# The two halves of the last weight tile issued from two engines' DMA queues

## The diff under test

`landed` moves out of SyncE's block so that both engines can use it. SyncE issues half 0 of the last tile only. ScalarE, after its last table load, waits for the same load to land that SyncE waits for, and issues half 1 on its own queue. Tiles, bytes, places and TensorE's waits are as before.

```diff
@@ -531,6 +531,14 @@
+        def landed(kind, t):
+            if kind == "mem":
+                return memt_loaded, 16
+            if kind == "pair":
+                pair, _, _, count = RING[kind, t]
+                return stream_loaded[pair], 16 * count
+            return loaded(kind, t)
+
@@ -566,14 +574,6 @@
-            def landed(kind, t):
...
@@ -585,8 +585,7 @@
                 elif kind == "last":
-                    for i in range(2):
-                        sp.dma_start(last_half(i), last_tile[i]).then_inc(last_loaded[i], 16)
+                    sp.dma_start(last_half(0), last_tile[0]).then_inc(last_loaded[0], 16)
                 else:
                     load(kind, t)
             sp.wait_ge(y_ready, 1)
@@ -1174,6 +1173,8 @@
                 if s < 2:
                     read_row(s)
             fn(scrap[:, :], ident[:, 0:1], ACT.Sqrt)
+            act.wait_ge(*landed(*LOADS[-1 - LATE_AHEAD]))
+            act.dma_start(last_half(1), last_tile[1]).then_inc(last_loaded[1], 16)
             act.wait_ge(both_ready, 1)
```

## The program it belongs to

```python
def reference(x, mem, ...):
    ...
        # 1. mixer: RG-LRU branch and short-convolution branch, merged
        x = layer_norm(DN_ALPHA * x + merged @ w_mix_out[l], ln1_g[l], ln1_b[l])
        ...
        # 2. cross-attention into 256 memory tokens
        x = layer_norm(DN_ALPHA * x + att @ w_xo[l], ln2_g[l], ln2_b[l])
        # 3. gated ConvFFN
        gate = causal_dwconv(x @ w_ffn_gate[l], ffn_conv_w[l]) + ffn_conv_b[l]
        ffn = (jax.nn.gelu(gate) * (x @ w_ffn_up[l])) @ w_ffn_down[l]
        x = layer_norm(DN_ALPHA * x + ffn, ln3_g[l], ln3_b[l])
    return x
```

## Where the time went without the edit

| | |
|---|---|
| time, median of 3 (lowest, highest) | 319.66 us (317.85, 319.76) |
| profiled execution: time, span of the slowest core | 318.14 us, 316.3 us |
| PE, PEld busy | 294.3 us (93%), 245.1 us (77%) |
| DVE, ACT busy | 142.5 us (45%), 130.5 us (41%) |
| HBM read | 100.79 MB |
| weight queue (q1), share of 16 DMA engines | 95.5% |

### Its profile

One profiled execution on the slowest core, in us unless ns is written; L12 is line 12 of the kernel. 1 busy time (PEld: TensorE's weight loads), 2 busy tenths in 40 slices (PEclk: granted clock), 3 DMA queues, 4 the chain that ended last, 5 costly groups with the idle time before them and its releaser, 6 DMA issues.

```text
span 316.3 us, 10172 instructions; the slowest of 8 cores (314.8 to 316.3 us)
## 1 busy us (share of the span) xinstructions
PE 294.3 (93%) x4590; PEld 245.1 (77%) x4590; DVE 142.5 (45%) x301; ACT 130.5 (41%) x243; POOL 12.7 (4%) x42
## 2 busy tenths in 40 slices
PE   7798999999999988999999797999999999997783
PEld 7588888888888876999999797999967568655351
DVE  2667366879779767711462244101624121220203
ACT  3633765777778476700171143102235131230230
POOL 0043000000000000000110000000300000000000
PEclk9999999999999997999999998899999999999999
DMA  7999999999999999999999999999999999999991
GB/s 191 306 329 327 328 339 307 308 335 329 328 347 319 348 324 352 316 355 326 324 348 343 328 338 329 351 331 325 331 334 341 324 326 335 343 335 325 333 347 52
DMA packets 16606, 101.70 MB, mean 321 GB/s; under 512 B 1842, under 2 KB 2226, under 8 KB 6067
## 3 DMA queue, kind: packets, MB, share of 16 engines
q1 hardware_dynamic: 16416, 100.92, 95.5%
q10 hardware_dynamic: 148, 0.14, 0.1%
HBM read 100.79 MB, written 0.26 MB: 319 GB/s over the span
## 4 chain that ended last, share of the span: by engine, by line
DMA 88%; SPq 9%; PE 1%; issue 1%; DVE 1%; DVEq 0%
DMA ring<-in_stream 62%; DMA over_mem<-in_stream 11%; DMA more<-in_stream 9%; SPq L562 7%; DMA mem_t<-in_memt 3%; DMA more<-in_single 2%; SPq L559 1%; SPq L567 1%; PE ps L904 1%; SPq L583 0%; DVE dev L1501 0%; DVE dev L1509 0%; DVE stats L1492 0%; PE ps L944 0%; DVEq L228 0%
## 5 line engine op out<-in xcount | busy, mean ns | idle before, releaser
L610 PEld LDWEIGHTS ps<-xw,ring 128*64 128x64 f32 x1536 | 46.9, 137 | 6.3 <-issue 5.2
L610 PE MATMUL ps<-xw,ring 128*64 128x68 f32 x1536 | 49.2, 224 | 1.1 <-DMA ring<-in_single 0.9
L610 PE MATMUL ps<-act,ring 128*64 128x68 f32 x1344 | 47.3, 227 | 1.7 <-issue 1.7
L610 PEld LDWEIGHTS ps<-act,ring 128*64 128x64 f32 x1344 | 43.5, 139 | 5.8 <-issue 3.8
L630 PE MATMUL ps<-x_hi,lw_hi 128*128 128x512 f32 x64 | 25.9, 405 | 2.4 <-DVE lw_lo L1211 2.3
L631 PE MATMUL ps<-x_lo,lw_hi 128*128 128x512 f32 x64 | 25.0, 390 | 0.0
L632 PE MATMUL ps<-x_hi,lw_lo 128*128 128x512 f32 x64 | 24.9, 389 | 0.0
L616 PE MATMUL ps<-act,ring 128*128 128x68 f32 x192 | 24.1, 279 | 0.0
L616 PEld LDWEIGHTS ps<-act,ring 128*128 128x128 f32 x192 | 22.4, 192 | 0.9
L1243 DVE SCALAR_TENSOR_TENSOR u<-ps,par,u 128x511 f32<-128x511 f32 (+2 forms) x24 | 17.9, 747 | 1.9 <-ACT u L1022 1.3
L1146 ACT ACTIVATE gs<-ps 128x264 f32<-128x264 f32 (+1 forms) x6 | 2.2, 372 | 35.6 <-PE ps L610 35.6
(11 more groups left out here) (224 smaller groups left out, 493.2 us busy)
## 6 DMA issues: line engine op xcount, KB each, us to landing
ring<-in_stream SPq DMA_DIRECT2D x61, 1024.0 KB, 9.4
more<-in_stream SPq DMA_DIRECT2D x10, 1024.0 KB, 9.0
over_mem<-in_stream SPq DMA_DIRECT2D x10, 1024.0 KB, 9.0
ring<-in_single SPq DMA_DIRECT2D x18, 512.0 KB, 18.8
ring<-in_xt SPq DMA_DIRECT2D x3, 512.0 KB, 8.4
more<-in_single SPq DMA_DIRECT2D x3, 512.0 KB, 7.6
ring<-in_gates SPq DMA_DIRECT2D x2, 512.0 KB, 18.0
mem_t<-in_memt SPq DMA_DIRECT2D x1, 1024.0 KB, 9.4
```

Source lines behind the costliest of these rows:

```text
L610: ins = mm(o[c:c + COLS], w[:, c:c + COLS], rhs, start=first, stop=last)
```

## Timing with the edit

Slower: a run takes 0.95% more time than it did.

The changed kernel took 323.63 us (median of 6 runs) and the kernel before 319.71 us in the same comparison (median of 6, from 317.85 to 326.59). These medians are 1.2% apart; the ratio that counts, 1.0095 with a 95% interval of 1.0053 to 1.0138, leaves out runs in the chip's slower state, such as one of the changed kernel at 345.04 us with four cores at clocks of 0.83 to 0.85. The six times of the kernel before are the three known ahead of the prediction (317.85, 319.66, 319.76) and then 322.05, 326.59 and 319.02, so it too took longer in some of the later ones. The profiled execution of the changed kernel took 323.43 us, and its slowest core spanned 321.6 us.

What follows compares the result with a forecast made beforehand. The prediction took the arrival of weights to bound the kernel where the change acts. From about 319.4 us before, a 0.8 us delay less up to 0.3 us saved, likeliest plus 0.4 us, gave 319.8 us, range 318.2 to 321.1.

Steps and rivals of the forecast that it cites:

- The place of the effect: Whole kernel: nothing before 304.9 us moves, and the last stretch is otherwise untouched, statistics and stores included.
- The centre and the range: Whole kernel: 319.8 us, range 318.2 to 321.1, from a centre of before near 319.4; 0.94 for within 1%.
- Next to nothing can be won by issuing half 1 earlier: Last tile: half 1's issue starts some 0.3 us earlier, which saves at most TensorE's 0.27 us wait.
- The third single: From 304.9 us: half 1 shares the DMA engines, so this load can land about 0.8 us later, delaying TensorE as much.
- A net cost of about 0.4 us at the end: Last stretch: 0.8 us less up to 0.3, less again where half 1 overtakes only in part; likeliest plus 0.4 us.
- ScalarE pays nothing for the issue: Near the end: ScalarE has nothing to do between 303.1 and 312.30 us, so issuing half 1 costs it nothing.

Runs made afterwards that it cites:

- the wait alone: Against the changed kernel, SyncE issues both halves again and ScalarE keeps only its wait for the landing: 317.53 us, ratio 1.0004.

## Looking back

### Why the prediction was wrong, and in which step

The main cause of the measured 0.95% is a loss of TensorE's clock, most of it early in the kernel, and not the moved issue. In the profiled execution of the changed kernel the slowest core lost 13.1 us of TensorE time before 140 us, by a half clock between 10 and 21 us and spells at 0.81 after it. That was more than the kernel could hide on that core. The load of the memory tile (the 256 memory tokens, whose place is free only when the mixer's merged result is finished) was issued 6.5 us later than before, no weights were requested meanwhile, and the core ended 5.5 us later than it had before. Two kernels made from the kernel before show the same without the change. With 8.2 us of added TensorE work, the two cores that also lost 5.1 us to a half clock ended at 317.9 and 318.2 us and the six others at 311.1 to 315.6. With 13.3 us of added work it took 322.37 us, where the kernel before took 317.31, and its slowest core showed a wait of 9.0 us for that load, as the changed kernel's had shown 9.1. The changed kernel itself, timed again on two chips, took 1.0005 (0.9984 to 1.0025) and 1.0008 (0.9990 to 1.0025) times the kernel before.

- *The place of the effect.* The prediction said that nothing before the last tile's issue, 304.9 us, moves. This is the step that failed for the measured comparison: on the slowest core everything from 10 us on had moved. The diff gives no path for it, and two repeats showed none; the time had moved all the same, since the core's TensorE clock, 0.999 in the profile of before, was 0.945. What is shown is that such a loss of TensorE time is enough for the measured difference. That it was unrelated to the change is likely and not shown. The long half clock came back in both repeats of the changed kernel, on one core each, and on two cores each of two kernels that have no moved issue. The spells of 0.81 in the mixer came back in no profiled execution, so the kernel before was never seen under them, and the changed one not a second time.
- *The centre and the range.* It forecast 319.8 us in 318.2 to 321.1 and got 323.63. The range was made from the three times of before, 1.9 us apart, as if the clocks of one profiled execution, 0.981 to 0.999, were the kernel's own. The chance of 0.94 went to a change within 1%, and the comparison gave 0.95%; that this lay just inside is luck, as its cause was no part of the reasoning. The repeats gave 0.05 and 0.08%.
- *Next to nothing can be won by issuing half 1 earlier.* Right. TensorE's only wait for the last tile had been 0.27 us, and no kernel with the second queue was faster.
- *The third single, the tile ahead of the last one, is delayed by up to 0.8 us because half 1 shares the DMA engines with it.* Not seen. From the last issue to the end of TensorE's wait for that tile, it took 4.27 to 4.88 us with two queues and 4.55 to 4.71 with one.
- *A net cost of about 0.4 us at the end.* The size was near by luck, as the way was another: 0.2 to 0.35 us, since half 0 now lands together with half 1 and TensorE waits about 0.5 us for it. No timing here resolves this; the traces show it, with 5.44 to 5.73 us from the third single to the last store on 24 cores with two queues against 5.24 to 5.27 on 21 of 22 with one.
- *ScalarE pays nothing for the issue.* Right: it took 317.51 us with wait and issue, 317.53 with the wait alone, and 317.52 in the kernel before.

Open is why the clock fell in the first comparison. The core with the loss had its first input chunk about 1.7 us later than before (its first conversion began at 5.97 us instead of 4.29), and TensorE stood idle until 10.37 instead of 8.76 us before its first real matmul; the half clock followed. In every trace with the usual 18 warming matmuls and such a long half clock, the first real matmul began at 10.16 us or later; but other cores began as late (10.38 and 10.61 us) and had none, or a short one, so this is not the whole condition. With 26 warming matmuls in place of 18 the changed kernel took 317.62 us, beside 317.51 without, on a chip where the loss of time was absent. Why the clock fell to 0.81 in spells is open altogether.

### What to carry to other kernels

When a change acts in the last 15 us, look first whether the two traces are already apart at the start of that stretch: here 3.1 of the slowest core's 5.5 us were, and the rest came of a TensorE that was late by then. Issuing the two halves from two queues did not make them land sooner while the weights still streamed at some 330 GB/s, and it took from the first half its lead over the second. A kernel whose two bottlenecks run neck and neck, as this one's TensorE and weight stream do, can hide one loss and show two, and the place where they meet (here one wait of the loading queue on a computed result) is where to look for the slack and where to add some.

### What the runs showed of the hardware that was not expected

- A granted TensorE clock of 0.81, in spells, at the same times on two neighbouring cores (6 and 7, from 30 to 40 us) with 1.00 on cores 4 and 5. In the same execution it came on every core from some 260 us on (means of 0.86 to 0.94 from 260 to 280 us, where the kernel before had 1.00); in the profiled executions of the eight later runs the mean clock of no core was under 0.974.
- A long half clock (some 10 us, 5.1 us of TensorE time lost) cost nothing that can be seen on one core of the changed kernel (314.2 us). In the kernel with 8.2 us of added TensorE work, the cores that had it ended 2.3 us or more behind all others.
- 5.1 us of added TensorE work cost 0.4 us, 8.2 us cost 1.0 us, and both 5.1 us.
- The kernel before took 319.71 us in one comparison and 317.5 and 317.3 us in two others: the occasion moved it by 0.7%, nearly as much as the difference that was to be explained.
